# Second attention of a float32 transformer kernel: compressed scores computed inside the next query tile, their softmax kept in PSUM, and the first query tile projected before the compressed keys

### Which function is being tuned?

```python
proj = h @ w_in                                   # queries, six k/v tensors, gates
q = proj[..., :ATTN_WIDTH].reshape(B, S, hkv, g_sz, dh) * dh ** -0.5
kv = proj[..., ATTN_WIDTH:ATTN_WIDTH + 6 * kvw].reshape(B, S, 6, hkv, dh)
k_cmp, v_cmp, k_slc, v_slc, k_win, v_win = [kv[:, :, i] for i in range(6)]
gates = jax.nn.sigmoid(proj[..., ATTN_WIDTH + 6 * kvw:].astype(jnp.float32))
...
kc = compress(k_cmp, cmp_pos[0], cmp_w1[0], cmp_w2[0])    # gelu(blocks @ w1) @ w2, 31 keys
vc = compress(v_cmp, cmp_pos[1], cmp_w1[1], cmp_w2[1])
c_valid = c_end[None, :] <= t
s_c = jnp.einsum('bshgd,bchd->bhgsc', q, kc).astype(jnp.float32)
s_c = s_c + head_bias(rel_table, t - c_end[None, :], hkv)
s_c = jnp.where(c_valid, s_c, NEG_INF)
p_c = jax.nn.softmax(s_c, axis=-1) * c_valid
o_cmp = jnp.einsum('bhgsc,bchd->bshgd', p_c.astype(h.dtype), vc)
...
o = gates[..., 0:1] * o_cmp + gates[..., 1:2] * o_slc + gates[..., 2:3] * o_win
return o.reshape(B, S, ATTN_WIDTH) @ w_o
```

### What does the change do?

The softmax's working copies move from SBUF to PSUM: scores are biased in place in banks 4 and 5, the exponentials go to the other half of the same banks, the reciprocals to banks 6 and 7. The factor that blanks the first rows (`cmp_ok`) is multiplied into the gates once instead of into each tile's factors. Values and gates are turned after the key half of the compression instead of after both halves. The first query tile is projected before the compressed keys are finished. The scores of tile s-1 stand after three of the eight pieces of tile s, and VectorE does the softmax of tile s-1 ahead of `b_query` of tile s.

```diff
--- before.py
+++ after.py
@@ -190,7 +190,9 @@
         c_st = gen[:, 6016:6048].rearrange("p (n s) -> p n s", n=4)
         xg = mid[:, 8:12, :].rearrange("p a t -> p (a t)")[:, 0:1984].rearrange("p (v m n) -> p v m n", v=2, m=16)
         xgs = gsp[:, 0:3968].rearrange("p (s v n) -> p s v n", s=2, v=2)
-        c_s = [mid[:, 13, 256 * b:256 * b + 256].rearrange("p (e n c) -> p e n c", e=2, n=NB) for b in range(2)]
+        c_s, c_e = [[bank[4 + b][:, at:at + 256].rearrange("p (e n c) -> p e n c", e=2, n=NB) for b in range(2)]
+                    for at in (0, 256)]
+        c_rec = [bank[6 + b][:, 256:264] for b in range(2)]
         c_p = [mid[:, 14, 256 * b:256 * b + 256].rearrange("p (e n c) -> p e n c", e=2, n=NB) for b in range(2)]
         gel = mid[:, 15, 0:248].rearrange("p (v k n) -> p v k n", v=2, k=2)
 
@@ -703,7 +705,7 @@
                 split_hi(B_KC + u)
             act.wait_ge(gates_raw, 1)
             act.activation(gfeat, gfeat, ACT.Sigmoid).then_inc(gates_sig, 1)
-            act.wait_ge(b_cleared, 5)
+            act.wait_ge(b_cleared, 3)
             for v in range(2):
                 for u in range(11 + 4 * v, 15 + 3 * v):
                     split_hi(B_KC + u)
@@ -717,7 +719,7 @@
 
             def c_soft(k, i):
                 act.wait_ge(c_shift, i * RING + k + 1)
-                act.activation(c_p[k % 2], c_p[k % 2], ACT.Exp).then_inc(c_exp, 1)
+                act.activation(c_e[k % 2], c_p[k % 2], ACT.Exp).then_inc(c_exp, 1)
 
             def c_keep(k, i):
 
@@ -728,15 +730,15 @@
             for s in range(DC + 2):
                 if s < DC:
                     split_hi(B_Q + s + AHEAD)
-                    keep_q(s % RING, s // RING)
+                if s == DC:
+                    act.wait_ge(unit_used, B_Q + DC)
+                    for e in range(2):
+                        queries_hi(0, e, 4 * TQ_A + TQ_B)
                 if 1 <= s <= DC:
+                    keep_q((s - 1) % RING, (s - 1) // RING)
                     c_soft((s - 1) % RING, (s - 1) // RING)
                 if s >= 2:
                     c_keep((s - 2) % RING, (s - 2) // RING)
-                if s == DC - 1:
-                    act.wait_ge(unit_used, B_Q + DC)
-                    for e in range(2):
-                        queries_hi(0, e, 4 * TQ_A + TQ_B)
 
             def b_soft(m, i):
 
@@ -1171,11 +1173,15 @@
                             [wsp[:, u % RING, h, (m % 4) * 256:(m % 4) * 256 + 256] for h in range(2)], m == 0, m == 15)
                     if m % 4 == 3:
                         x.then_inc(unit_used, 1)
-            for r in range(2):
-                pe.wait_ge(v_feat, r + 2)
-                to_tokens(bank[4 + r], b_vf[r]).then_inc(v_mm, 1)
-            pe.wait_ge(gates_sig, 1)
-            to_tokens(bank[7], gfeat).then_inc(gates_mm, 1)
+                if v == 0:
+                    for r in range(2):
+                        pe.wait_ge(v_feat, r + 2)
+                        to_tokens(bank[4 + r], b_vf[r]).then_inc(v_mm, 1)
+                    pe.wait_ge(gates_sig, 1)
+                    to_tokens(bank[7], gfeat).then_inc(gates_mm, 1)
+            pe.wait_ge(q_free, 9)
+            pe.wait_ge(gelu_ready, 1)
+            project(B_Q, bank[0][:, :])
             pe.wait_ge(k_raw, 2)
             for v in range(2):
                 pe.wait_ge(gelu_ready, v + 1)
@@ -1212,17 +1218,19 @@
                                      ident[:, :])
                 x.then_inc(c_t, 1)
 
-            pe.wait_ge(vtok_ready, 3)
-            pe.wait_ge(kc_ready, 2)
-            pe.wait_ge(gates_ready, 1)
-            for s in range(DC + 1):
+            for s in range(1, DC + 1):
                 if s < DC:
                     pe.wait_ge(q_free, 8 + s + 1)
-                    project(B_Q + s, bank[s % RING][:, :])
-                if s >= 1:
-                    c_scores((s - 1) % RING, (s - 1) // RING)
+                    project(B_Q + s, bank[s % RING][:, :], part=range(3))
+                if s == 1:
+                    pe.wait_ge(b_cleared, 5)
+                    pe.wait_ge(kc_ready, 2)
+                    pe.wait_ge(gates_ready, 2)
+                c_scores((s - 1) % RING, (s - 1) // RING)
                 if s >= 2:
                     c_turn((s - 2) % RING, (s - 2) // RING)
+                if s < DC:
+                    project(B_Q + s, bank[s % RING][:, :], part=range(3, DC))
 
             def b_scores(m, i):
                 b, pp, blk, e = m % 2, m // 8, (m % 8) // 2, m % 2
@@ -1725,8 +1733,6 @@
 
 
             scaled_lo(2, "attn1")
-            for b in range(2):
-                dve.memset(c_s[b], NEG).then_inc(b_cleared, 1)
             dve.memset(vcz, 0.0).then_inc(b_cleared, 1)
             dve.memset(kcz, 0.0).then_inc(b_cleared, 1)
             rms(2)
@@ -1768,16 +1774,28 @@
                 dve.tensor_tensor(b_vf[r], bank[4 + r][:, :], rstd[:, :], ALU.mult).then_inc(v_feat, 1)
             dve.wait_ge(unit_used, B_G + 1)
             dve.tensor_tensor(gfeat, bank[6][:, :], rstd[:, :], ALU.mult).then_inc(gates_raw, 1)
+            def b_query(k, i):
+                dve.wait_ge(q_ready, i * RING + (DC + k + 1 - RING))
+                dve.wait_ge(unit_used, i * RING + (B_Q + k + 1))
+                dve.scalar_tensor_tensor(out=q_new[:, k, :], in0=bank[k][:, :], scalar=HD ** -0.5, in1=rstd[:, :],
+                                         op0=ALU.mult, op1=ALU.mult).then_inc(q_free, 1)
+
             for r in range(2):
                 dve.wait_ge(v_mm, r + 2)
                 dve.tensor_copy(vtok[:, r, :], bank[4 + r][:, :]).then_inc(vtok_ready, 1)
             dve.wait_ge(gates_mm, 1)
             dve.tensor_copy(gates, bank[7].rearrange("p (n h) -> p n h", n=NB)[:, :, 0:48]).then_inc(gates_ready, 1)
+            dve.wait_ge(gates_ready, 1)
+            dve.tensor_scalar(gates[:, 0, 0:48:3], bank[7][:, 0:48:3], col("cmp_ok"), None, ALU.mult).then_inc(gates_ready, 1)
+            dve.wait_ge(vtok_ready, 3)
+            for b in range(2):
+                dve.memset(bank[4 + b][:, 0:256], NEG).then_inc(b_cleared, 1)
+            b_query(0, 0)
             for v in range(2):
                 dve.wait_ge(gel_mm, v + 1)
                 dve.tensor_copy(gel[:, v], bank[2 + v][:, 0:256].rearrange("p (k n) -> p k n", k=2)[:, :, 0:62]
                                 ).then_inc(gel_ready, 1)
-            dve.wait_ge(b_cleared, 5)
+            dve.wait_ge(b_cleared, 3)
             dve.wait_ge(kc_mm, 1)
             for e in range(2):
                 x = dve.tensor_copy(kcz[e * HD:e * HD + HD, e, :, 0:NCMP],
@@ -1788,53 +1806,43 @@
                     "p (g d) -> p g d", g=KV))
             x.then_inc(kc_ready, 1)
 
-            def b_query(k, i):
-                dve.wait_ge(q_ready, i * RING + (DC + k + 1 - RING))
-                dve.wait_ge(unit_used, i * RING + (B_Q + k + 1))
-                dve.scalar_tensor_tensor(out=q_new[:, k, :], in0=bank[k][:, :], scalar=HD ** -0.5, in1=rstd[:, :],
-                                         op0=ALU.mult, op1=ALU.mult).then_inc(q_free, 1)
-
             def c_softmax(k, i):
 
                 b = k % 2
                 n = i * RING + k + 1
-                sc, pr = c_s[b], c_p[b]
+                sc, pr, ex = c_s[b], c_p[b], c_e[b]
                 rows = "p e n c -> p (e n) c"
                 dve.wait_ge(c_qk, n)
-                src = bank[4 + b][:, 0:256].rearrange("p (e n c) -> p e n c", e=2, n=NB)
                 for blk in range(NB):
                     w = 8 * blk + 7
-                    x = dve.tensor_tensor(sc[:, :, blk, 0:w], src[:, :, blk, 0:w],
+                    x = dve.tensor_tensor(sc[:, :, blk, 0:w], sc[:, :, blk, 0:w],
                                           bias_c[:, bass.ds(i * 4 + 2 * (k // 2) + 8 * (k % 2), 2), 32 - w:32], ALU.add)
                 x.then_inc(c_biased, 1)
                 dve.wait_ge(c_biased, n)
                 dve.tensor_reduce(c_st[:, 0, :], sc.rearrange(rows), AX_X, ALU.max).then_inc(c_factor, 1)
-                dve.wait_ge(c_factor, (n - 1) * 5 + 1)
+                dve.wait_ge(c_factor, (n - 1) * 4 + 1)
                 dve.wait_ge(c_t, n)
                 dve.tensor_tensor(pr.rearrange(rows), sc.rearrange(rows),
                                   c_st[:, 0, :].unsqueeze(2).to_broadcast([P, 8, 32]), ALU.subtract).then_inc(c_shift, 1)
                 dve.wait_ge(c_exp, n)
-                dve.tensor_reduce(c_st[:, 1, :], pr.rearrange(rows), AX_X, ALU.add).then_inc(c_factor, 1)
-                dve.wait_ge(c_factor, (n - 1) * 5 + 2)
-                dve.reciprocal(c_st[:, 2, :], c_st[:, 1, :]).then_inc(c_factor, 1)
-                dve.wait_ge(c_factor, (n - 1) * 5 + 3)
+                dve.tensor_reduce(c_st[:, 1, :], ex.rearrange(rows), AX_X, ALU.add).then_inc(c_factor, 1)
+                dve.wait_ge(c_factor, (n - 1) * 4 + 2)
+                dve.reciprocal(c_rec[b], c_st[:, 1, :]).then_inc(c_factor, 1)
+                dve.wait_ge(c_factor, (n - 1) * 4 + 3)
```

(15 more changed lines are left out.)

### What did one profiled run look like?

The page is one execution under the profiler, slowest core; times in us unless marked ns, Lnnn a source line. Parts: engine busy times, 40 slices in busy tenths (PEclk is TensorE's granted clock), DMA queues, the critical chain, the costliest instruction groups (busy, mean ns, idle before and its releaser), DMA issues.

```text
span 2043.0 us, 29277 instructions
## 1 busy us (share of the span) xinstructions
PE 1943.9 (95%) x9688; PEld 1623.0 (79%) x9688; DVE 972.6 (48%) x2289; ACT 836.8 (41%) x1520; POOL 815.2 (40%) x390
## 2 busy tenths in 40 slices
PE   7999999999989999999999998999999799999896
PEld 5897888888777989878888887877888587777784
DVE  5554655321445777456652115557411644545414
ACT  4564222232443777442222224222223356666523
POOL 3633544444374011135454442545444145252440
PEclk9999999999999999999999998999999999999998
DMA  7532554322242122135442222322223122121221
GB/s 242 166 100 95 192 176 169 105 94 92 73 165 75 38 70 78 39 107 194 164 166 100 94 96 77 106 93 98 92 94 102 42 73 73 51 72 52 73 72 41
DMA packets 70027, 209.56 MB, mean 103 GB/s; under 512 B 9739, under 2 KB 15115, under 8 KB 69948
## 3 DMA queue, kind: packets, MB, share of 16 engines
q1 hardware_dynamic: 57724, 174.72, 26.0%
q10 hardware_dynamic: 12224, 33.85, 5.1%
HBM read 196.90 MB, written 8.49 MB: 101 GB/s over the span
## 4 chain that ended last, share of the span: by engine, by line
PE 62%; issue 21%; POOL 9%; DVE 6%; ACT 2%; POOLq 0%; DVEq 0%; ACTq 0%
PE bank L964 16%; PE bank L966 16%; PE bank L965 16%; POOL wsp L447 9%; PE bank L1266 3%; PE bank L1235 1%; PE bank L1246 1%; PE bank L1423 1%; PE bank L1130 1%; PE bank L1442 1%; PE bank L1107 1%; PE bank L1018 1%; PE bank L1434 1%; PE bank L1118 1%; DVE gen L2094 1%
## 5 line engine op out<-in xcount | busy, mean ns | idle before, releaser
L447 POOL TENSOR_TENSOR wsp<-raw,wsp 128x1024 fp32r<-128x1024 f32 x294 | 730.7, 2491 | 1001.9 <-ACT wsp L540 1001.7
L964 PE MATMUL bank<-xs,wsp 128*128 128x512 f32 x1320 | 522.5, 396 | 19.2 <-issue 8.4
L965 PE MATMUL bank<-xs,wsp 128*128 128x512 f32 x1320 | 516.7, 391 | 0.0
L966 PE MATMUL bank<-xs,wsp 128*128 128x512 f32 x1320 | 516.6, 391 | 0.0
L540 ACT ACTIVATE wsp<-raw 128x1024 fp32r<-128x1024 f32 x294 | 307.5, 1052 | 235.3 <-PE bank L966 206.7
L964 PEld LDWEIGHTS bank<-xs,wsp 128*128 128x128 f32 x1320 | 249.6, 189 | 76.1 <-issue 15.1
L964 PE MATMUL bank<-xk,wsp 128*128 128x512 f32 x752 | 293.6, 390 | 9.8 <-DVE xk L1548 5.1
L965 PE MATMUL bank<-xk,wsp 128*128 128x512 f32 x752 | 293.0, 390 | 0.0
L966 PE MATMUL bank<-xk,wsp 128*128 128x512 f32 x752 | 292.9, 390 | 0.0
L966 PEld LDWEIGHTS bank<-xs,wsp 128*128 128x128 f32 x1320 | 249.4, 189 | 52.5
L965 PEld LDWEIGHTS bank<-xs,wsp 128*128 128x128 f32 x1320 | 249.8, 189 | 51.2 <-issue 1.0
(11 more groups left out here) (297 smaller groups left out, 2438.5 us busy)
## 6 DMA issues: line engine op xcount, KB each, us to landing
raw<-weights SPq DMA_DIRECT2D x294, 512.0 KB, 3.5
gen<-ada ACTq DMA_DIRECT2D x48, 512.0 KB, 3.6
tmp<-mid SPq DMA_DIRECT2D x64, 128.0 KB, 3.0
bias_b<-bias_row ACTq DMA_DIRECT2D x1, 4096.0 KB, 37.3
mid<-bias_b SPq DMA_DIRECT2D x8, 512.0 KB, 3.9
hT<-xT SPq DMA_DIRECT2D x2, 1024.0 KB, 9.6
bias_a<-bias_row ACTq DMA_DIRECT2D x1, 2048.0 KB, 17.5
mid<-bias_a SPq DMA_DIRECT2D x8, 256.0 KB, 2.9
```

The source lines that it names most:

```text
L447: pool.tensor_tensor(wsp[:, slot, 1, :], raw[:, slot, :], wsp[:, slot, 0, :].bitcast(F32), ALU.subtract).then_inc(w_ready, 1)
L964: pe.matmul(dst, w[0], x[0], start=first, stop=False)
L965: pe.matmul(dst, w[0], x[1], start=False, stop=False)
L966: return pe.matmul(dst, w[1], x[0], start=False, stop=last)
```

### How long did it take before?

| what | value |
| --- | --- |
| median of 3 runs | 2047.74 us |
| the profiled execution's own time | 2044.9 us |
| span of the profiled execution | 2043.0 us |
| TensorE matmul busy | 1943.9 us (95%) |
| VectorE, ScalarE, GpSimd busy | 972.6, 836.8, 815.2 us |
| prelude, 605.0 to 612.5 us: TensorE busy, granted clock | 7.47 of 7.50 us, 0.78 |
| prelude, 612.5 to 657.9 us: TensorE busy, granted clock | 45.37 of 45.40 us, 1.00 |
| prelude, 657.9 to 667.1 us: TensorE busy, granted clock | 3.42 of 9.20 us, 0.78 |

### What was predicted before the run?

The prediction took TensorE to bound the prelude, with losses at both ends: 3.8 us at the start plus 3.9 us at the end, 7.7 us less. It expected 2040.0 us, between 2036.5 and 2043.5.

### What happened to the run time?

About level: a run takes 0.43% less time than it did.

The changed kernel took 2037.98 us (median of 5 runs, 2037.58 to 2038.77) against 2047.74 us for the kernel before (5 runs, 2045.34 to 2048.14): a ratio of 0.9957, with an interval from 0.9944 to 0.9969. A whole run is too coarse a ruler for parts of 1 us, so the experiments are read by a *stage* of the trace: from VectorE's scaling of the gate projection, just as the compression begins, to its first bias step of the main attention.

What follows compares the result with a forecast made beforehand.

Steps and rivals of the forecast that it cites:

- 3.8 and 3.9 us: Prelude's two ends: 3.8 us net from an earlier first query tile, 3.9 us net from one last softmax instead of two.
- the first query tile starting 4.5 us earlier, ahead of the keys: Prelude start: the tile's weights are ready near 600.5 us, so it can start 4.5 us before the compressed keys are finished.
- 4.5 and 1.6 less 2.2 us: Prelude start: 4.5 us earlier start, about 1.6 us less lost at full clock, about 2.2 us for finishing keys behind the tile.
- leaving one of them the gain of 3.9 us: Prelude end: 10.2 us with two softmaxes becomes 5.0 us with one; 1.3 us of scores and turns move ahead; net 3.9 us.
- the 1.44 us: Last two softmaxes: a step waits 1.44 us beside GpSimd, named as partly the reason for the 10.2 us.
- In the middle nothing was lost: Middle of the prelude: nothing changes; a softmax takes 3.56 us, five remaining tile pieces about 3.4 us; TensorE should not wait.
- The way to a slower time: Softmax in PSUM twice as long, next query about 1.7 us late in seven steps, 2052 us; chance of slower 0.04.
- 5.0 us forecast: Prelude end, after the last tile: scaling the query 0.7, scores 0.9, softmax 3.4, together 5.0 us.
- 7.7 us forecast: Whole kernel: 7.7 us less, the sum of 3.8 us at the prelude's start and 3.9 us at its end.

### Why was the prediction right or wrong?

**The main cause.** The kernel became faster because TensorE lost waits and slow time at both ends of the second attention's prelude: the stage from the scaling of the gates to the main attention's first bias step fell from 82.11 to 74.82 us. At the start the first query tile no longer stands behind a wait for results that it does not need; at the end VectorE no longer stands still beside GpSimd in the last softmaxes, and one softmax instead of two is left there. A kernel with the start of the change alone had 78.54 us, so the start gave 3.57 us and the end 3.72 us. The prediction's 3.8 and 3.9 us were near both, and its 2040.0 us near the measured 2037.98 us. But two of its reasons do not carry these sums, and their closeness does not confirm them.

**The first step that failed: that the gain at the start comes from the first query tile starting 4.5 us earlier, ahead of the keys.** As an account of the changed kernel the sum comes out. Counted from the scaling of the gates, the tile started after 16.00 us instead of 20.35 us, 4.35 us earlier; it ran at the full granted clock (1.00 where it was 0.78), which saved 1.5 us; and finishing the keys behind it took 2.2 us, as forecast: together 3.7 us, where 3.57 us was measured. (The forecast's own terms, 4.5 and 1.6 less 2.2 us, make 3.9 us and not the 3.8 us that it wrote.)

The reason is what failed. With the tile put back behind the keys and all else as changed, the stage was 74.11 us, 0.71 us shorter still. And in the kernel before, with only TensorE's three waits for the finished keys, the values and the gates moved from ahead of the first tile to ahead of the first scores, the stage fell to 78.67 us, by 3.44 us. The cause is the place of the wait. The first tile needs none of these results, but in TensorE's queue the wait stood ahead of it: 1.85 us of pause, after which the tile's first nine matmuls took 3.7 us to the next start (605.03 to 608.71 us) instead of 2.1 us in the changed kernel (600.05 to 602.19 us), another 1.5 us. The prediction saw that the tile waited for the keys, but took the new order of tile and keys to be what frees it. The order frees the tile only because it takes it out from behind the wait. The early turns of values and gates, to which the prediction gave no time of their own, are worth 0.83 us where the keys stay ahead: the tile then starts 17.60 us after the scaling of the gates, and 18.43 us with the waits moved alone.

**The second: that the two softmaxes behind the last tile were by themselves the loss at the end, and leaving one of them the gain of 3.9 us.** With the scores put back behind whole tiles, so that two softmaxes stand there again, and the rest as changed, the stage grew by 0.95 us only, not by 3.9. About half of the end's 3.72 us was VectorE standing still beside GpSimd's query remainders, in the kernel before 1.95 us in all: a blanking of two numbers per partition took 1.16 us (0.23 us in the softmax after it) and the product after it 1.44 us (0.42 us). Folding the blanking into the gates once, as the first part added, gave 1.64 us. The other 2.08 us can be had in two ways that overlap: moving the softmax to PSUM gave 1.13 us before the scores' place was changed, and 0.10 us after; moving the scores gave 1.98 us first, and 0.95 us second. The prediction named the 1.44 us, but only as a side remark and as if all of it were waiting (1.02 us was), and gave the 1.16 us no part.

These worths hold for that order of the parts. No run moved the scores alone with the blanking left in every softmax. In the kernel with only the working copies put back into SBUF, GpSimd's query remainders end at 658.70 us, ahead of the last product at 660.44 us, before which the blanking would stand; it would then cost no more than the 0.26 us that it takes up when nothing holds it. That gives an estimated stage of 74.92 + 0.26 = 75.2 us, about 3.3 of the end's 3.72 us. So leaving one softmax was probably enough for most of the gain; what the runs show is that it was not needed for it.

The Trainium skill, page "SBUF — State Buffer", section "SBUF: two separate sides", calls the port pair that VectorE and GpSimd share an exclusive lock, taken by a VectorE step in a two-port mode or with two SBUF inputs. The traces agree for the product: it reads two SBUF tensors where it stalled, and in the kernel with the scores put back and the softmax in PSUM the same product began 0.10 us after GpSimd's query remainders and still took 0.42 us. The blanking that stalled reads one SBUF tensor and a factor per partition; whether it ran in a two-port mode the traces do not show.

**What held.** In the middle nothing was lost. A step of the tile loop takes 6.53 us before and 6.52 us after, and VectorE waits for TensorE. The way to a slower time, a softmax twice as long in PSUM, did not come about: it takes 3.27 us there against 3.56 us. From the last tile's end to the last turn it was 5.4 us, 5.0 us forecast: 0.85 us until the query was scaled, 1.14 us until the scores could be biased and 3.43 us for the softmax until the turn began, where the forecast had 0.7, 0.9 and 3.4 us. TensorE's wait of 1.20 us for GpSimd's query remainders ran beside that softmax and did not lengthen it.

**What was not in the sum.** The clearings of the score buffers moved out of the norm ahead of the stage: 0.26 us. With the stage this makes 7.55 us of the 7.7 us forecast. The medians of the first comparison differ by 9.8 us, but the kernel before took 2046.4 us in the median of two longer series, and the unchanged rest of the span behind the stage moved by itself between 1374 and 1377 us in these traces (span less the first bias step: 1376.2 before, 1377.2 changed, 1374.0 with the tile behind the keys). The difference beyond 7.55 us is not explained by any part of the change.

### What carries over to other kernels?

A wait in an in-order queue stops everything behind it, so put it at the first instruction that needs the result; here that alone gave 3.4 us, nearly what the whole rearranged start gave (3.6 us). When a change has several parts, run each undone and some alone: parts that hide the same wait are worth more when they come first (the scores' place 1.98 us) than when they come second (0.95 us), and one (the tile ahead of the keys) cost 0.7 us, which the total hid. Measure such parts on a stage between two fixed instructions of the trace, since whole runs of the kernel before scatter by 6 us.

### What did the runs show of the hardware?

A step of 128x2 elements stood 1.16 us, and once 2.45 us, beside a GpSimd subtraction in SBUF; its size says nothing of its price there. GpSimd loses too: in the kernel before, five of its weight remainders took about 2.64 us, each begun 0.03 to 0.04 us behind the start of the softmax's last product (654.53 and 654.50 us), and in the changed kernel they took 2.38 us. This depends on the moment and not on SBUF alone: with only the working copies put back into SBUF they took 2.38 us as well. The granted clock went with one pause: with TensorE's three waits moved, so that the 1.85 us ahead of the first tile are gone and the 0.62 us among the small products are left, the same tile ran at 1.00. At the start of the main attention, however, the clock fell to 0.50 in the kernel before (667.1 to 671.1 us) and in the changed one (658.9 to 663.2 us) alike, though TensorE's idle time in the stretch ahead of it fell from 5.8 us (9.20 less 3.42) to 2.1 us (5.70 less 3.65).
